# V and U projection units of a token tile fused into one 512-column unit in an eight-core decoder layer

**Trace summary.** The page is one execution under the profiler, slowest core; times in us unless marked ns, Lnnn a source line. Parts: engine busy times, 40 slices in busy tenths (PEclk is TensorE's granted clock), DMA queues, the critical chain, the costliest instruction groups (busy, mean ns, idle before and its releaser), DMA issues.

```text
span 497.7 us, 9154 instructions; the slowest of 8 cores (485.0 to 497.7 us)
## 1 busy us (share of the span) xinstructions
PE 487.5 (98%) x3590; PEld 431.6 (87%) x3590; DVE 277.2 (56%) x893; ACT 158.1 (32%) x387; POOL 53.8 (11%) x122
## 2 busy tenths in 40 slices
PE   7899999999999999999899999999999999999998
PEld 6788888886676788887688899889999999999997
DVE  0472787997889848547462432722566666663000
ACT  1354825124211524371725412431332222221000
POOL 0000089250300082000000000000000000000000
PEclk9989999999999999997999988898888888888889
DMA  7992000202240469595233499944777776545650
GB/s 207 316 316 84 1 2 0 84 2 84 93 163 22 161 84 196 182 302 200 86 97 130 140 308 337 360 160 157 221 236 240 249 248 232 181 151 216 244 197 22
DMA packets 18314, 83.52 MB, mean 168 GB/s; under 512 B 3052, under 2 KB 6236, under 8 KB 11072
## 3 DMA queue, kind: packets, MB, share of 16 engines
q1 hardware_dynamic: 16016, 79.99, 49.1%
q0 software_dynamic: 1536, 1.78, 2.5%
q10 hardware_dynamic: 720, 1.17, 0.8%
HBM read 80.61 MB, written 1.72 MB: 165 GB/s over the span
## 4 chain that ended last, share of the span: by engine, by line
PE 91%; ACT 3%; DMA 3%; DVE 1%; issue 1%; ACTq 1%; POOL 0%; DVEq 0%; POOLq 0%
PE pair L1733 75%; PE pair L1689 3%; DMA W<-in_w_in 3%; PE pair L1780 2%; PE pair L2132 1%; PE pair L1678 1%; PE pair L2160 1%; PE pair L1824 1%; PE pair L2013 1%; PE pair L1745 1%; PE pair L1961 1%; ACTq L717 0%; PE pair L1992 0%; PE pair L1862 0%; ACT Sn L947 0%
## 5 line engine op out<-in xcount | busy, mean ns | idle before, releaser
L1733 PE MATMUL pair<-XB,W 128*128 128x134 f32 x832 | 115.4, 311 | 0.0
L1733 PEld LDWEIGHTS pair<-XB,W 128*128 128x128 f32 x832 | 114.9, 223 | 0.0
L1733 PE MATMUL pair<-XW,W 128*128 128x258 f32 (+4 forms) x448 | 102.6, 383 | 4.5 <-DVE XW L1078 3.4
L1733 PE MATMUL pair<-W,XW 128*128 128x256 f32 x432 | 101.6, 391 | 0.0
L1733 PEld LDWEIGHTS pair<-XW,W 128*128 128x128 f32 x448 | 80.0, 197 | 22.2 <-DVE XW L1078 4.3
L1733 PEld LDWEIGHTS pair<-W,XW 128*128 128x128 f32 x432 | 83.2, 195 | 13.4 <-issue 1.8
L1733 PE MATMUL pair<-A,W 128*128 128x134 f32 x352 | 45.8, 300 | 0.0
L1733 PEld LDWEIGHTS pair<-A,W 128*128 128x128 f32 x352 | 45.8, 211 | 0.0
L1055 ACT ACTIVATE cv<-UB,cols 128x134 f32<-128x134 f32 x44 | 21.8, 498 | 67.8 <-DVE UB L1613 50.0
L1135 DVE RECIPROCAL rs<-rs 128x258 f32<-128x258 f32 (+3 forms) x20 | 32.4, 1619 | 11.3 <-ACT rs L731 11.3
L1733 PE MATMUL pair<-XA,W 128*128 128x134 f32 x256 | 33.5, 300 | 0.0
(11 more groups left out here) (367 smaller groups left out, 580.2 us busy)
## 6 DMA issues: line engine op xcount, KB each, us to landing
W<-in_w_up SPq DMA_DIRECT2D x22, 1024.0 KB, 6.0
W<-in_w_down SPq DMA_DIRECT2D x16, 704.0 KB, 4.8
W<-in_w_in SPq DMA_DIRECT2D x9, 1024.0 KB, 4.9
W<-in_w_xkv SPq DMA_DIRECT2D x8, 1024.0 KB, 14.3
W<-in_w_out SPq DMA_DIRECT2D x4, 1024.0 KB, 4.9
W<-in_w_xq SPq DMA_DIRECT2D x4, 1024.0 KB, 12.4
W<-in_w_xo SPq DMA_DIRECT2D x4, 1024.0 KB, 18.9
stage<-in_xc SPq DMA_DIRECT2D x3, 1032.0 KB, 16.2
```

The lines of the kernel that those rows point to most:

```text
L1733: ins = nc.tensor.matmul(out, *pairs[k], start=k == (6 if early else 0), stop=k == (5 if early else len(pairs) - 1))
```

**Old kernel.**

| | before |
|---|---|
| measured, median of 3 | 466.67 us |
| profiled execution, slowest core | 497.7 us span (cores 485.0 to 497.7) |
| TensorE busy | 487.5 us, 98% |
| VectorE, ScalarE, GpSimd busy | 277.2, 158.1, 53.8 us |
| chain that ended last | PE 91%, ACT 3%, DMA 3% |
| granted TensorE clock, mean of the core | 0.912 |

**Task.**

```python
z = xn @ p['w_in']                       # xn = rmsnorm(x); w_in: 1024 x 2560
q = z[..., :768]; k = z[..., 768:1536]
v = z[..., 1536:2304]; u = z[..., 2304:]
q = rope_partial(rmsnorm(q, p['q_norm']), pos) * (HEAD_DIM ** -0.5)
k = rope_partial(rmsnorm(k, p['k_norm']), pos)
# v of head group 2 (dilation 16) and u are wanted for all 1024 tokens
```

**Change tried.** The V and the U unit of a token tile become one unit, VU. Its panels are the neighbouring slots of V and U, and its moving operand is both side by side, 512 columns, which fill the bank. ScalarE evicts the V half, then (for even tiles) takes the root of the preceding key unit and does the next chunk, and then evicts the U half, which frees the bank. The sums of the second key unit of a chunk are placed behind the first VU unit, where they stood behind the first V unit. Unit numbers that order other steps are renamed.

```diff
     for c in range(4):
         units += [("K", 2, ct, c, (pk,)) for ct in range(2)]
-        units += [("V", 2, t, None, (pv,)) for t in (2 * c, 2 * c + 1)]
-        units += [("U", 0, t, None, (pu,)) for t in (2 * c, 2 * c + 1)]
+        units += [("VU", 2, t, None, (pv, pu)) for t in (2 * c, 2 * c + 1)]
...
-        for c in range(4):
-            if c < 3:
-                steps[unit_of("V", 2 * c + 1)] = [(chunk_squares, c + 1)]
...
-                if kind == "U":
-                    src = src.rearrange("p (g h) -> p g h", g=16)
+                if kind == "VU":
+                    act.wait_ge(rt_n, t // 2 + 1)
+                    nc.scalar.activation(V[:, V_AT[2] + t], src[:, 0:WB], ACT.Copy, scale=RT[:, t:t + 1])
+                    if t % 2 == 0:
+                        head_root(KQ.index(i - 1))
+                        if t < 6:
+                            chunk_squares(t // 2 + 1)
+                    src = src[:, WB:2 * WB].rearrange("p (g h) -> p g h", g=16)
+                else:
+                    src = src[:n, 0:WB]
...
-            if i - 1 in KQ and i not in EXTRA:
+            if i - 1 in KQ and i not in EXTRA and kind != "VU":
                 if UNITS[i - 1][:3] == ("K", 2, 0):
                     token_roots(UNITS[i - 1][3])
                 head_root(KQ.index(i - 1))
...
-            if kind in ("V", "U"):
-                if kind == "U" or a == 2:
-                    xs = [XW[:, k, PITCH * t:PITCH * t + P] for k in range(KT)]
-                elif a == 1 and t < CLS:
+            if kind == "VU":
+                s = SLOT_OF[panels[0]]
+                assert SLOT_OF[panels[1]] == s + 1
+                out = out.rearrange("p (s n) -> p s n", s=2)
+                pairs = [(XW[:, k, PITCH * t:PITCH * t + P], W[:, s:s + 2, k]) for k in range(KT)]
+            elif kind == "V":
+                if a == 1 and t < CLS:
```

More of the change, by code:

```diff
@@ L473, in unit_of @@
         return index((kind,))[n]
-    WB_AT = [unit_of("U", 7), unit_of("K", 8)]
+    WB_AT = [unit_of("VU", 7), unit_of("K", 8)]
     UT_AT = [unit_of("K", 9), unit_of("UX")]
-    L_AT = [unit_of("K", 10), unit_of("V", 8)]
-    MZ_AT = [unit_of("VX", 1), unit_of("V", 13)]
+    L_AT = [unit_of("K", 10), unit_of("V", 0)]
+    MZ_AT = [unit_of("VX", 1), unit_of("V", 5)]
     MEM_AT = unit_of("Q", 1)
@@ L528, in _ @@
         sp.dma_start(wglu[:], I["w_glu"]).then_inc(wg_ld, 16)
-        sp.wait_ge(mm, unit_of("V", 11) + 1)
+        sp.wait_ge(mm, unit_of("V", 3) + 1)
         sp.dma_start(XM, I["mem"]).then_inc(xm_ld, 16)
@@ L784, in outputs @@
             ins.then_inc(y_c, 1)
-        steps = {unit_of("U", 1): [(step_sizes,)], unit_of("K", 3): [(step_angles,)], unit_of("VX", 1): [(memory_squares,)],
+        steps = {unit_of("VU", 1): [(step_sizes,)], unit_of("K", 3): [(step_angles,)], unit_of("VX", 1): [(memory_squares,)],
                  WB_AT[0]: [(input_weights, 0), (other_token_roots,)]}
-        for c in range(4):
-            if c < 3:
-                steps[unit_of("V", 2 * c + 1)] = [(chunk_squares, c + 1)]
         between = {}
@@ L820, in _ @@
             else:
-                n, dst, scale = {"V": lambda: (P, V[:, V_AT[g] + t], (12 + t, 13 if t == CLS else 8 + t, t)[g]),
-                                 "VX": lambda: (EX, VE[:, g], 14), "U": lambda: (P, U[:, :, t], t),
+                n, dst, scale = {"V": lambda: (P, V[:, V_AT[g] + t], (12 + t, 13 if t == CLS else 8 + t)[g]),
+                                 "VX": lambda: (EX, VE[:, g], 14), "VU": lambda: (P, U[:, :, t], t),
                                  "UX": lambda: (EX, US[:].rearrange("p (h g) -> p h g", h=16), 14)}[kind]()
-                src = src[:n, 0:WB]
-                if kind == "U":
-                    src = src.rearrange("p (g h) -> p g h", g=16)
+                if kind == "VU":
[8 more added lines that the diff above has]
+                    src = src[:n, 0:WB]
                 if kind == "UX":
                     src = src.rearrange("p (g h) -> p h g", g=16)
-                if kind == "U" or kind == "V" and g == 2:
-                    act.wait_ge(rt_n, t // 2 + 1)
-                else:
+                if kind != "VU":
                     act.wait_ge(rt_n, 5)
-                if kind == "U":
+                if kind == "VU":
                     act.wait_ge(x_g, 9)
                     act.wait_ge(x_sq, 3)
-                if kind == "V" and g < 2:
+                if kind == "V":
                     act.wait_ge(e_tab, 1)
                 nc.scalar.activation(dst, src, ACT.Copy, scale=RT[:n, scale:scale + 1]).then_inc(ev_a, 1)
-            if i - 1 in KQ and i not in EXTRA:
+            if i - 1 in KQ and i not in EXTRA and kind != "VU":
                 if UNITS[i - 1][:3] == ("K", 2, 0):
@@ L1865, in state_outputs @@
                 ins.then_inc(y_p, 1)
-        steps = {MEM_AT: (memory_rows,), unit_of("V", 14): (sample_additions, 0), unit_of("VX", 2): (sample_additions, 1)}
+        steps = {MEM_AT: (memory_rows,), unit_of("V", 6): (sample_additions, 0), unit_of("VX", 2): (sample_additions, 1)}
         assert not set(steps) & {at - n for at in Y_AT for n in range(2)}
@@ L1900, in _ @@
                 window_sums(x)
-            if i - 1 in KQ and i != unit_of("V", 8):
+            if i - 1 in KQ and i != unit_of("V", 0):
                 head_sums(KQ.index(i - 1))
-            if i == unit_of("V", 9):
+            if i == unit_of("V", 1):
                 head_sums(KQ.index(unit_of("K", 13)))
```

**Effect.** Change in run time: +1.4%.

The changed kernel takes 473.64 us (median of four, 473.11 to 474.69) against 466.76 us (median of four, 464.82 to 468.13): the ratio is given as 1.0139, with a 95% interval of 1.0104 to 1.0175. By the medians it is 6.9 us slower (473.64 / 466.76 = 1.0147); the interval is 4.9 to 8.2 us.

The account below looks back on a forecast made before the run. The prediction took TensorE as the limit, busy 98% of the span and 91% of the chain of waits. Its terms summed as 466.7 + 5.5 + 0.4 - 0.5 - 0.9 = 471.2 us, range 467.5 to 474.5.

Parts of the forecast that it names:

- The wait: At the first fused unit, TensorE idles from 20.09 us until the U panel lands at 25.64 us: +5.5 us.
- nothing later gives it back: After the start, nothing was said to be idle enough to recover the 5.5 us.
- the pause may give back part of the clock: At the start, right after the idle time, TensorE was to regain some granted clock: -0.9 us.
- the two small terms below: Fewer weight switches over the eight pairs, -0.5 us, and the later scaling of the next chunk on ScalarE, +0.4 us.
- Fewer weight switches: In the eight fused V and U pairs, at most some 0.8 us to win, put in at -0.5 us.
- The scaling of the next chunk: On ScalarE, behind the second key unit's root, with under 1 us before the next key unit reads it: +0.4 us.
- The strongest way to the other side: At the start, unprofiled, a wait under 1 us, and halved weight switches winning 1 to 2 us: 465.5 us.

**Why the prediction was right in its direction and short in its size.**

**The main cause.** The fused first unit needs the U panel, which is issued behind a window chunk and a 258 KB table and lands 4.8 us after the key units are done (median of eight cores; 6.8 us on the slowest). TensorE stands still for that long and then works at half clock for some 5 us. The kernel before with this one wait added, and nothing fused, took 475.4 us where the kernel before took 468.8 beside it, and 473.3 and 474.1 where that took 467.6: 6.6 and 6.1 us lost, and 6.9 with the change (473.6 against 466.8). With the units of the first chunk alone kept apart, the loss was gone: 0.9998 of the time before (0.996 to 1.0035). With the U panel issued ahead of the window chunk it was gone too from the slowest core, with every fused unit in place: 1.0006 (0.9967 to 1.0044).

**The wait was read rightly.** The forecast took issue time plus landing time of the U panel (8.74 + 16.9 = 25.6 us) less the start of the first V unit (20.1) in the trace of before: 5.5 us. The changed kernel shows a median of 4.8 us, from 2.9 to 7.0 over the cores. That nothing later gives it back held as well. From the first matmul on the state-input weights, behind the last chunk (at 110 to 113 us with the change), to the end, the median core takes 358.3 us with the change, 359.0 with the wait alone and 359.1 with the first chunk apart, so the whole difference lies ahead of that point.

**The step that failed: "the pause may give back part of the clock", -0.9 us.** This term of the sum has the wrong sign. The granted clock fell to 0.50 in the pause, the lower of the two levels, 1.2 GHz, and stayed there for some 5 us of work behind it. From the first fused unit to the next key unit it took 18.2 us on the slowest core, and 15.56 us for the same work with the U panel issued earlier, on a core whose pause was 0.9 us: 2.6 us lost. The 8 tenths that the forecast read from the page of before stand in its third slice (24.9 to 37.3 us), not in the fourth. They come from a granted clock of 0.81 from 30 to 37.5 us, which cores 6 and 7 alone had in that one execution; the other six cores were at 1.00 there, so there was nothing for a pause to give back. The Trainium skill, "TensorE: Matmul & The Clock Gate", "What's actually happening", has the rule that fits the rows: the clock gate opens with activity and closes again with idleness, between 1.2 and 2.4 GHz. The trace agrees, with 0.50 from 27 to 32 us. With the wait and this term as the traces have them, and the two small terms below at nothing, the sum is 466.8 + 4.8 + 2.6 = 474.2 us, where 473.6 was measured and 471.2 forecast. That the measured time still lay within the forecast's range, 467.5 to 474.5 us, owes something to the width of that range. That the lost clock is worth 2.6 us is shown in the traces, not in the measured times. The kernel before delayed by 4.9 us of work at full clock came out at 1.0143 (1.0075 to 1.0211), not told apart from the one with the pause and the slow clock (about 1.013). In the mean over the eight cores the first took 468.3 us and the second 470.0, with 462.1 before, but from three and two runs and with delays of 4.9 and 5.9 us, so this share stays open.

**Fewer weight switches, -0.5 us: nothing came of it.** From start to start one fused unit takes 6.87 us (from 70.33 to 77.20 in the trace with only the first chunk apart) and one V or U unit 3.45 (from 74.52 to 77.97 in that of the kernel before with the added wait), so a pair wins 2 x 3.45 - 6.87 = 0.03 us, and eight pairs 0.2. The forecast took 0.1 us a unit to be there for the winning, from a row length of 3.62 us; that length holds the tail of the last record, during which the next matmul already runs. A weight load of 128 columns takes 190 ns (the median below, kernel before) and a record of 256 columns 3.45 us / 16 = 216 ns, so the load was hidden before as well.

```profile
L1733 PEld LDWEIGHTS pair<-W,XW x240: 186/190/223, 45.8 to 176.4; 128*128 128x128 f32 x120
```

The Trainium skill, "TensorE: Matmul & The Clock Gate", "Wait — 56ns, not 53.3ns?", gives a fixed 2.5 ns for each matmul at full clock. By that, an estimate from the page, 8 pairs of 16 spared records win 0.3 us. The trace agrees, with 0.2.

**The scaling of the next chunk, +0.4 us in all: right in kind, 0.1 to 0.2 in size.** ScalarE starts it behind the root of the second key unit, and on the changed kernel it ends just as the next key unit wants it, for chunk 2 at 67.87 us (timelines of ScalarE and TensorE, core 2):

```profile
62.76 1.91 ACT L694 ACTIVATE sq<-stage 128x2064 f32<-128x2064 f32 x1
64.57 3.30 ACT L700 ACTIVATE XW<-stage,cols 128x258 f32<-128x258 f32 x8
```

```profile
60.89 7.03 PE L1737 MATMUL pair<-W,XW 128*128 128x512 f32 x16
67.92 3.75 PE L1737 MATMUL pair<-XW,W 128*128 128x258 f32 x16
```

60.89 + 6.87 is 67.76, so TensorE waits 0.16 us. Chunks 1 to 3 took 22.61, 22.55 and 22.45 us fused and 22.52 to 22.53 each apart (67.6 us in all both ways): gains and waits cancel to within 0.1 us.

**The strongest way to the other side** was that without the profiler the panel would land nearly with the V panel. It did not happen: the measured loss of 6.9 us is as large as the one in the traces, where the core that reaches chunk 1 last does so 6.7 us later.

**What to carry to other kernels.**

Two units that become one need the inputs of both at the start of the first. Before fusing, set the landing time of each input beside the time at which the fused unit would begin, at the first use above all, and move the issue of the late one; here that one line of issue order took the time back to 1.0006 of before. Look at all cores as well as at the slowest: with the panel issued earlier the slowest core lost nothing, but the mean over the eight was 463.9 us against 462.6 before, 1.3 us more. Where matmul time goes by columns and the weight loads (190 ns) are shorter than the matmuls (216 ns), a wider moving operand wins nearly nothing. Count a pause of TensorE of some 5 us as more than its length, for the work behind it may run at half clock.

**What the runs showed of the hardware.**

- After pauses of 2.9 to 7.0 us ahead of the first fused unit, the stretch from it to the next key unit took 1.7 to 2.9 us longer than its 15.56 us. In the kernel with the panel issued earlier, pauses of 0.9 to 1.7 us left it at 15.56, and those of 2.4 and 2.9 us cost 1.6 and 1.7.
- With the panel issued earlier, a wait of 1.6 us on the median core is invisible in the time of the slowest one (1.0006), though the mean over the cores grew by 1.3 us (six runs against sixteen). The cores of before reach this point between 17.7 and 23.0 us, and the wait for the second panel fell on the early ones: the latest was at chunk 1 at 38.9 us, against 38.6 before.
- A 32-bit contraction of 512 columns leaves two records of 429 ns each (6.87 us / 16), one of 256 columns two of 216 ns.
